# Half of the prompt chunk's weighted expert rows moved from the latent layer to the first tail step

## The diff under test

The prompt chunk's first 64 v rows stay where they were. Its other 64 become turns of the tail's first step: after the 36 early u rows, they alternate with the remaining 92 u rows. TensorE sums them in two PSUM banks that chunk 2 later uses, with ScalarE's diagonals, and VectorE adds the sum to the prompt's rows (`add_peer(0)`) after that step's dot products, before the prompt's last norm. The 64 v rows that stay are still summed by VectorE and added before the norm of the second latent chunk. The place of ScalarE's softmax in a step is now counted in turns instead of rows of v.

```diff
--- before.py
+++ after.py
@@ -245,15 +245,31 @@
     C1 = CH0[1]
     steps = [[("u", C1)]] + [[("u", c + 1), ("v", c)] for c in range(C1, NCH - 1)] + [[("v", NCH - 1)]]
     DIAGS = 4
-    SOFT_AT = 96
+    SOFT_LAG = 22
+    FRONT_V = SLOTS // 2
 
 
     PIECES = PH + 4
     EARLY_SLOTS, EARLY = 6, 36
     EARLY_ROWS = 2
-
-
-    turns = [(*step[n % len(step)], n // len(step)) for step in steps for n in range(len(step) * SLOTS)]
+    late_v = SLOTS - FRONT_V
+    first_turns = [("u", C1, k) for k in range(EARLY)]
+    for i in range(SLOTS - EARLY):
+        first_turns.append(("u", C1, EARLY + i))
+        n0, n1 = (j * late_v // (SLOTS - EARLY) for j in (i, i + 1))
+        first_turns += [("v", 0, FRONT_V + k) for k in range(n0, n1)]
+    step_turns = [first_turns] + [[(*step[n % len(step)], n // len(step)) for n in range(len(step) * SLOTS)]
+                                  for step in steps[1:]]
+    turns = [turn for part in step_turns for turn in part]
+    diffs_at, begin = {}, 0
+    for step, part in zip(steps, step_turns):
+        done = EARLY_ROWS * (2 * PH - 2) if begin == 0 else 0
+        if step[0][0] == "u" and step[0][1] + 1 < NCH:
+            diffs_at[step[0][1] + 1] = begin + done + (len(part) - done) * PH // PIECES
+        begin += len(part)
+    u_end = {c: n for n, (table, c, k) in enumerate(turns) if table == "u" and k == SLOTS - 1}
+
+
     taken = {"vector": 0, "tensor": 0}
     by, count_after = [], []
     for table, c, k in turns:
@@ -270,6 +286,8 @@
         fills[r] += 1
         landings.append(16 * fills[r])
     last_by_tensor = {c: k for (table, c, k), b in zip(turns, by) if b == "tensor"}
+    first_by_tensor = {c: SLOTS - len([1 for (_, c_, _), b in zip(turns, by) if b == "tensor" and c_ == c])
+                       if c == 0 else 0 for c in last_by_tensor}
     RING0 = 5
     assert NT[0] == 1
 
@@ -835,13 +853,13 @@
                 if by[turn] != "tensor":
                     continue
                 r, n = slot_of[turn], count_after[turn]
-                if k == 0 and c - C1 >= 2:
-                    pe.wait_ge(sums_free, c - C1 - 1)
+                if k == first_by_tensor[c] and c >= 2:
+                    pe.wait_ge(sums_free, c - 1)
                 pe.wait_ge(diag_ready, n)
                 pe.wait_ge(row_in[r], landings[turn])
                 for i in range(2):
                     last = nc.tensor.matmul(psum[2 * (c % 2) + i][:, :], diag[:, (n - 1) % DIAGS, :],
-                                            ring[r][:, i * 512:(i + 1) * 512], start=(k == 0), stop=(k == last_by_tensor[c]))
+                                            ring[r][:, i * 512:(i + 1) * 512], start=(k == first_by_tensor[c]), stop=(k == last_by_tensor[c]))
                 last.then_inc(row_used["tensor"], 1)
                 if k == last_by_tensor[c]:
                     pe.drain().then_inc(sums_full, 1)
@@ -1051,10 +1069,11 @@
                 if ph == 0:
                     soft(0)
 
-            def diags(c, k0, k1):
-
-                for turn, (table, c_, k) in enumerate(turns):
-                    if by[turn] != "tensor" or c_ != c or not k0 <= k < k1:
+            def diags(t0, t1):
+
+                for turn in range(t0, t1):
+                    table, c, k = turns[turn]
+                    if by[turn] != "tensor":
                         continue
                     n = count_after[turn] - 1
                     if n >= DIAGS:
@@ -1062,16 +1081,21 @@
                     run(diag[:, n % DIAGS, :], ident[:, :], ACT.Identity, scale=gw[:, c, k:k + 1]).then_inc(diag_ready, 1)
 
             soft(C1)
-            for step in steps:
+            first = 0
+            for step, part in zip(steps, step_turns):
                 v_chunk = [c for table, c in step if table == "v"]
                 u_chunk = [c for table, c in step if table == "u"]
                 for c in v_chunk:
                     act.wait_ge(gw_ready, c - C1 + 1)
-                    diags(c, 0, SOFT_AT)
+                end = first + len(part)
                 if u_chunk and u_chunk[0] + 1 < NCH:
+                    middle = diffs_at[u_chunk[0] + 1] + SOFT_LAG
+                    diags(first, middle)
                     soft(u_chunk[0] + 1)
-                for c in v_chunk:
-                    diags(c, SOFT_AT, SLOTS)
+                    diags(middle, end)
+                else:
+                    diags(first, end)
+                first = end
                 for c in u_chunk:
                     gelu_dots(c)
                 if step is steps[0]:
@@ -1177,7 +1201,7 @@
                 for _ in range(n):
                     s_ = served[0]
 
-                    if s_ is None or s_ == 2 * SLOTS or (s_ == SLOTS and not gelu0[0]):
+                    if s_ is None or s_ == SLOTS + FRONT_V or (s_ == SLOTS and not gelu0[0]):
                         return
                     r = s_ % RING0
 
@@ -1511,7 +1535,7 @@
                     if ph and t == 1:
 
                         serve(2 * SLOTS)
-                        dve.wait_ge(slot0_used, RING0 + 2 * SLOTS)
+                        dve.wait_ge(slot0_used, RING0 + SLOTS + FRONT_V)
                         dve.wait_ge(final_in, 16)
                         add_sums(0, acc0)
                         dve.drain().then_inc(sums0_done, 1)
@@ -1559,7 +1583,7 @@
 
             def add_peer(c):
 
-                dve.wait_ge(sums_full, c - C1 + 1)
+                dve.wait_ge(sums_full, c + 1)
                 halves = [slice(i * 512, (i + 1) * 512) for i in range(2)]
                 if c == NCH - 1:
                     dve.wait_ge(row_used["vector"], count_after[-1])
@@ -1568,33 +1592,35 @@
                     add_sums(c, acc)
                 else:
                     for i, h in enumerate(halves):
-                        mark(V.tensor_tensor(acc[0][:, h], psum[2 * (c % 2) + i][:, :], gf_row[:, 1, h], ALU.mult))
+                        mark(V.tensor_tensor(acc[0][:, h], psum[2 * (c % 2) + i][:, :],
+                                             gf_row[:, 0 if c < NT[0] else 1, h], ALU.mult))
                     chain.wait()
                     dve.drain().then_inc(sums_free, 1)
                     link(V.tensor_tensor(x_all[:, c, :], x_all[:, c, :], acc[0], ALU.add))
 
             routed(C1)
             first = 0
-            for step in steps:
-                n_turns = len(step) * SLOTS
+            for step, part in zip(steps, step_turns):
                 if step is steps[-1]:
                     for a_ in acc:
                         link(V.memset(a_, 0.0))
-                left = n_turns - (next_turn[0] - first)
+                start = next_turn[0]
+                left = first + len(part) - start
                 if step[0][0] == "u" and step[0][1] + 1 < NCH:
                     for piece in range(PIECES):
                         route(step[0][1] + 1, piece)
                         rows(left * (piece + 1) // PIECES - left * piece // PIECES)
                 else:
                     rows(left)
-                first += n_turns
+                first += len(part)
                 for table, c in step:
                     if table == "u":
-                        dve.wait_ge(row_used["vector"], count_after[first - len(step)])
+                        dve.wait_ge(row_used["vector"], count_after[u_end[c]])
                         gelu_dots(c)
                         dve.drain().then_inc(gw_ready, 1)
                 if step is steps[0]:
                     dve.wait_ge(final_in, 48)
+                    add_peer(0)
                     final(0, hot[:, 0:D])
                 for table, c in step:
                     if table == "v":
@@ -1612,12 +1638,12 @@
                                      bass.IndirectOffsetOnAxis(ap=eidx[:, c, k:k + 1], axis=0)).then_inc(landed, 16)
 
             pool.wait_ge(head_ready, PH)
-            for n in range(2 * SLOTS):
+            for n in range(SLOTS + FRONT_V):
                 r = n % RING0
                 pool.wait_ge(slot0_used, n + 1)
                 fetch("u" if n < SLOTS else "v", 0, n % SLOTS, ring0[r], row0_in[r])
 
-            pool.wait_ge(slot0_used, RING0 + 2 * SLOTS)
+            pool.wait_ge(slot0_used, RING0 + SLOTS + FRONT_V)
             for turn, (table, c, k) in enumerate(turns):
                 r, before = slot_of[turn], held_before[turn]
                 if table == "u" and k % TOPK == 0:
```

## The program it belongs to

```
act = gelu(einsum('chkd,cd->chk', u_tab[eidx], x))
return einsum('chk,chkd->cd', g * act, v_tab[eidx])
...
x = x + g_f * peer(h, ...)
y = rmsnorm(x, final_g)
```

## Where the time went without the edit

| | us |
|---|---|
| median of 3 runs | 2681.24 (2674.95 to 2683.68) |
| the profiled execution | 2676.11, span 2674.0 |
| busy TensorE / VectorE / GpSimd | 1911.7 / 1728.2 / 1410.1 |
| indirect loads | 671.17 MB, 67.4% of 16 DMA engines' span |

### Its profile

One profiled execution on the slowest core, in us unless ns is written; L12 is line 12 of the kernel. 1 busy time (PEld: TensorE's weight loads), 2 busy tenths in 40 slices (PEclk: granted clock), 3 DMA queues, 4 the chain that ended last, 5 costly groups with the idle time before them and its releaser, 6 DMA issues.

```text
span 2674.0 us, 19693 instructions
## 1 busy us (share of the span) xinstructions
PE 1911.7 (71%) x5863; PEld 938.9 (35%) x5863; DVE 1728.2 (65%) x3577; ACT 466.6 (17%) x1065; POOL 1410.1 (53%) x1284
## 2 busy tenths in 40 slices
PE   6789667989877897794002777667767667777776
PEld 2568553444346546452001222222222222222222
DVE  1331486977689778488999666567666554444555
ACT  0451202541004200111001111111111111111211
POOL 0000001325635555033777777777777777777775
PEclk9899788999988998897556999999999999999999
DMA  9667455668966797264988999999999999999997
GB/s 292 194 202 229 160 170 158 212 190 303 356 212 222 253 368 282 79 221 133 351 272 267 378 383 400 363 365 388 384 378 372 359 379 387 409 409 409 410 409 318
DMA packets 310372, 803.72 MB, mean 301 GB/s; under 512 B 23230, under 2 KB 142830, under 8 KB 310260
## 3 DMA queue, kind: packets, MB, share of 16 engines
q0 software_dynamic: 184320, 671.17, 67.4%
q1 hardware_dynamic: 125948, 131.31, 15.1%
HBM read 799.44 MB, written 2.94 MB: 300 GB/s over the span
## 4 chain that ended last, share of the span: by engine, by line
DVE 25%; POOL 23%; PE 19%; DMA 17%; issue 12%; ACT 3%; DVEq 1%; SPq 0%; ACTq 0%; PEldq 0%; POOLq 0%; PEld 0%
POOL big L1611 14%; PE bank L625 8%; DMA big<-in_peer_v_dram,eidx 6%; PE bank L843 6%; POOL attn L1611 5%; POOL ring_more L1611 3%; DMA ring_more<-in_peer_v_dram,eidx 3%; DVE big L1209 3%; ACT work L866 2%; PE bank L609 2%; DMA attn<-in_peer_v_dram,eidx 2%; DMA h_all<-in_peer_u_dram,eidx 2%; DVE attn L1209 2%; DMA h_all<-in_peer_v_dram,eidx 1%; DMA ring_more<-in_peer_u_dram,eidx 1%
## 5 line engine op out<-in xcount | busy, mean ns | idle before, releaser
L843 PE MATMUL bank<-big,work 128*128 128x512 f32 x1196 | 591.3, 620 | 438.6 <-ACT work L866 255.9
L625 PE MATMUL bank<-big 128*128 128x128 f32 (+1 forms) x2336 | 678.4, 453 | 64.2 <-DVEq L1095 29.8
L1209 DVE CUSTOM_DVE_ANT_0 big<-big,h_all 128x1024 f32<-128x1024 f32 x319 | 384.6, 1225 | 273.1 <-DMA big<-in_peer_u_dram,eidx 270.1
L625 PEld LDWEIGHTS bank<-big 128*128 128x128 f32 x2336 | 375.2, 203 | 354.1 <-issue 329.9
L843 PEld LDWEIGHTS bank<-big,work 128*128 128x128 f32 x1196 | 207.8, 192 | 820.1 <-issue 446.2
L1611 POOL DMA_INDIRECT big<-in_peer_v_dram,eidx x341 | 364.6, 1069 | 106.0 <-issue 71.3
L1611 POOL DMA_INDIRECT big<-in_peer_u_dram,eidx x319 | 350.4, 1099 | 109.7 <-issue 96.1
L1611 POOL DMA_INDIRECT h_all<-in_peer_u_dram,eidx x78 | 90.1, 1156 | 557.5 <-DVEq L1557 420.7
L866 ACT ACTIVATE work<-ident,gw 128x128 f32<-128x128 f32 x448 | 178.6, 401 | 973.1 <-PE bank L843 973.1
L843 PE MATMUL bank<-attn,work 128*128 128x512 f32 x400 | 198.3, 620 | 73.4 <-DMA attn<-in_peer_v_dram,eidx 58.5
L1611 POOL DMA_INDIRECT attn<-in_peer_u_dram,eidx x129 | 144.5, 1120 | 161.9 <-DVEq L1295 76.3
(11 more groups left out here) (210 smaller groups left out, 1945.1 us busy)
## 6 DMA issues: line engine op xcount, KB each, us to landing
big<-in_w_in_dram SPq DMA_DIRECT2D x44, 1024.0 KB, 6.5
big<-in_w_ada_dram SPq DMA_DIRECT2D x24, 1024.0 KB, 7.3
big<-in_peer_w_q_dram SPq DMA_DIRECT2D x16, 1024.0 KB, 5.6
big<-in_w_rnn_o_dram SPq DMA_DIRECT2D x8, 1024.0 KB, 7.9
big<-in_w_attn_o_dram SPq DMA_DIRECT2D x8, 1024.0 KB, 7.4
big<-in_w_out_dram SPq DMA_DIRECT2D x8, 1024.0 KB, 13.1
big<-in_peer_v_dram,eidx POOLq DMA_INDIRECT x341, 6.6
big<-in_peer_u_dram,eidx POOLq DMA_INDIRECT x319, 6.4
```

The costliest lines, as they stand in the source:

```text
L625: last = nc.tensor.matmul(u[:, 0:n], w[:, k, col:col + P], src[:, k, 0:n], start=(k == 0), stop=(k == KD - 1))
L843: last = nc.tensor.matmul(psum[2 * (c % 2) + i][:, :], diag[:, (n - 1) % DIAGS, :], ring[r][:, i * 512:(i + 1) * 512], start=(k == 0), sto ...
L1209: V.tensor_tensor_reduce(ring[r], ring[r], h2_all[:, c, :], 1.0, 0.0, ALU.mult, ALU.add, dots[:, k:k + 1]).then_inc(row_used["vector"], 1)
```

## On the chip

Run time went up by 1.2%.

The changed kernel takes 2711.04 us in the median of 10 runs (2701.16 to 2724.82), against 2682.07 us for the kernel before in 10 runs: a ratio of 1.0115, 95% interval 1.0087 to 1.0143. It is 29 us slower. The profiled execution has a span of 2708.9 us, 34.9 us more than before.

What follows compares the result with a forecast made beforehand. The prediction took the tail to be bound by the indirect loads: 49 us of left-over gathers less 21 us gained in front made 28 us slower, 2709 us, with a range of 2683 to 2730.

Steps and rivals of the forecast that it cites:

- The gain in front: Before the tail: TensorE's waits of 15.85 and 9.4 us for VectorE shrink to about 2 us each, some 21 us gained.
- The price behind: In the tail: the 64 moved gathers are 87 us, 38 us fit in the first step, some 49 us are left over.
- the slack: In the tail's first step, 1250 to 1430 us: 104 gathers held, 132 possible at 1.37 us, so 28 fit, worth 38 us.
- the later pace: In the tail from 1750 to 2000 us: 183 gathers in 250 us, 1.37 us each; the first step may not reach it.
- the lost lead: At the step after the tail's first: fewer rows already loaded, one form in which the left-over 49 us show.
- the loads: In the tail: indirect loads set the pace, DMA busy 0.99, each gather more costing 1.37 us unless it falls in a slack.
- The strongest rival: First step takes 64 gathers without lengthening, VectorE pacing, whole front gain kept: 2660 us; faster by over 0.3% given 0.12.

## Afterwards

### Why the prediction was right, and what in it was not

**The main cause.** The change moves 64 gathers, of 128 rows each, into a stretch where GpSimd, which issues all gathers one after the other, has time for only some 26 of them. With the sums moved and the loads left out the kernel took 2652.48 us, with the loads 2711.04 us: the loads cost 59 us (45 to 72 with the intervals of the runs). The 64 sums cost nothing that shows: with them and without their loads the first step took 183.0 us, before the change 181.3. The change makes the part ahead of the tail shorter by 23 us in the traces (28 us by the runs, 17 to 39), and the net is 29 us slower.

**The gain in front** was forecast as 21 us, from two waits of TensorE for VectorE's rows (15.85 and 9.4 us) that would shrink to about 2 us each. That is the mechanism: the first wait became 1.71 us, the second went away but for a 1 us transpose, and the tail began 23 us earlier. A kernel that kept all rows in front and loaded the 64 in the tail as well took 2740.26 us, 29 us more than the changed one, so the gain reaches the end.

**The price behind** was forecast as 49 us: 64 gathers at the later steps' pace of 1.37 us, less a slack of 28 gathers in 180 us of the first step. It measured 59 us. The term that was off is the slack, sized by that pace: the 180 us started 127 gathers, 1.42 us each (180 / 127), not 132. Before they started 101 (the forecast's 104 counted gathers across a window's edge twice), so 26 fitted; the other 38 at 1.42 us are 54 us, most of the 59. The prediction had warned that the step might not reach the later pace, but put no term on it. The step itself became 49.2 us longer (181.3 to 230.5), and the part behind it 8.8 us: at the step's end 4 gathers of the next step had been started instead of 14, the lost lead that the prediction named. In these figures the price was undersized by 10 us and the gain by 2 to 8, and the two nearly cancelled. That 2709 us came so close is luck: the changed kernel's runs alone spread from 2701.16 to 2724.82 us, and their intervals do not exclude the forecast price and gain.

**What bounds the tail** was named only loosely, as "the loads", with the DMA's 0.99 busy share beside it. The share misleads. With the 64 loads given to SyncE, as blocks of the same size (128 consecutive rows), the kernel took 2674.76 us and the DMA moved 409 GB/s in the first step at a share of 1.03, where the changed kernel's had moved 365 at 0.98. With the 64 moved gathers of GpSimd cut to half the bytes it took 2712.08 us, no less than with whole ones, at 275 GB/s. Nor are scattered rows what slows the transfers: in the kernel before, from 2250 to 2500 us, GpSimd's gathers alone move 409 GB/s. So 39 of the 59 us (29 to 49) are GpSimd's issue; below that lies the bound of the transfers themselves, 20 us (7 to 33). The sum came out near all the same, as the price was taken per gather from a stretch where GpSimd issued without a longer pause (idle 55.5 of 250 us for 183 gathers, 0.30 us each).

The section "SWDGE vs HWDGE vs iDMA" of the Trainium skill's page "DMA: Bandwidth & Descriptors" says that GpSimd's cores compute the descriptors of its transfers in software, and that dedicated logic does it for SyncE's. The two runs are in line with that: 2712.08 us with half the bytes from GpSimd, 2674.76 us with all of them from SyncE.

**The strongest rival**, a first step that takes the 64 gathers without becoming longer (2660 us), is near what happens without the loads (183.0 us for the step, 2652.48 us). With them the step cannot keep its length, since 64 is more than the 26 that fitted. With only 32 rows moved the kernel took 2676.94 us (ratio 0.9978, interval 0.9951 to 1.0006): gain and price nearly balance.

### What to carry to other kernels

Before work is moved to an idle engine, ask what brings its operands there: here TensorE had the time for the sums, but the queue that issues their loads had not. Read the bound of a stretch of gathers from the issuing engine's row, its idle time by releaser, and from the GB/s beside the highest that the kernel reaches, and not from the DMA's busy share. Where all idle time was "issue" and the GB/s stayed below that (365 against 409 here), each gather more cost its whole period, and halving its bytes gained nothing; all "issue" alone does not tell, as GpSimd's row shows the same from 2250 to 2500 us of the kernel before, at 409 GB/s. And size a slack by the pace that the stretch itself can reach, with the neighbours as busy as they will be.

### What the runs showed of the hardware that was not expected

A gather's time on GpSimd goes with what VectorE does beside it. In the kernel before, the timelines of GpSimd and of VectorE's dot products from 1290 to 1300 us (start, length):

```profile
1290.27 0.94 POOL L1611 DMA_INDIRECT ring_more<-in_peer_u_dram,eidx  x1 [0.31 <-issue]
1291.52 0.94 POOL L1611 DMA_INDIRECT ring_more<-in_peer_u_dram,eidx  x1 [0.30 <-issue]
1292.76 0.94 POOL L1611 DMA_INDIRECT big<-in_peer_u_dram,eidx  x1 [0.30 <-issue]
1294.00 0.94 POOL L1611 DMA_INDIRECT big<-in_peer_u_dram,eidx  x1 [0.30 <-issue]
1295.25 1.97 POOL L1611 DMA_INDIRECT big<-in_peer_u_dram,eidx  x1 [0.31 <-issue]
1297.52 0.94 POOL L1611 DMA_INDIRECT big<-in_peer_u_dram,eidx  x1 [0.30 <-issue]
1298.76 1.97 POOL L1611 DMA_INDIRECT big<-in_peer_u_dram,eidx  x1 [0.31 <-issue]
```

```profile
1292.86 1.22 DVE L1209 CUSTOM_DVE_ANT_0 big<-big,h_all 128x1024 f32<-128x1024 f32 x1
1294.01 1.25 DVE L1209 CUSTOM_DVE_ANT_0 big<-big,h_all 128x1024 f32<-128x1024 f32 x1
1295.19 1.21 DVE L1209 CUSTOM_DVE_ANT_0 big<-big,h_all 128x1024 f32<-128x1024 f32 x1
1296.34 1.21 DVE L1209 CUSTOM_DVE_ANT_0 big<-big,h_all 128x1024 f32<-128x1024 f32 x1
1297.49 1.29 DVE L1209 CUSTOM_DVE_ANT_0 attn<-attn,h_all 128x1024 f32<-128x1024 f32 x1
```

Until 1292.86 us VectorE runs instructions of the expert choice, and the gathers take 0.94 us; beside dot products that follow each other without a gap, some take 0.94 and some 1.97 us. Counted over the whole execution, the 189 gathers whose first 0.94 us lay to nine tenths or more under dot products took 1.56 us on average, the 55 beside an idle VectorE 0.94 us. With a gap of 0.30 us between gathers the period is 1.24 us at best and some 1.86 us under dot products. VectorE's busy time alone does not give the pace, though: in the first step the half gathers took 1.50 us (180 / 120) with VectorE busy for 135 us, whole ones 1.42 us with 140 us. The cause within the chip was not tried. The section "SBUF: two separate sides" of the Trainium skill's page "SBUF — State Buffer" says that GpSimd and VectorE share a pair of ports as an exclusive lock, held for a whole instruction and taken also by VectorE instructions with two inputs in SBUF against a GpSimd instruction that reads SBUF. The dot products have two such inputs, and the longer gathers would fit that; but the gather from 1297.52 us lies wholly within a dot product (1297.49 to 1298.78) and takes 0.94 us, so the rows do not show this lock as the cause.

The DMA's busy share of 0.98 to 1.00 went with 363 to 383 GB/s in three windows of the changed kernel; 409 GB/s, held for 180 us with SyncE's transfers beside the gathers, stood at 1.03. A share near 1 is thus no sign that the engines move all that they can.
